# Causal masks in the maximum of VectorE's scan, and one fp32r product per key half for the row of 1/rms

### What is the reference?

```python
def rmsnorm(x, g):
    y = x * lax.rsqrt(jnp.mean(x * x, axis=-1, keepdims=True) + EPS)
    return y * g

def stick_breaking_attention(q, k, v):
    # A[t,s] = sigmoid(z_ts) * prod_{s<j<t} (1 - sigmoid(z_tj)), s < t
    ...
        z = jnp.einsum("bhqd,bhkd->bhqk", q[:, :, i0:kv], k[:, :, :kv]) * scale
        mask = s_pos < t_pos
        log_keep = jnp.where(mask, jax.nn.log_sigmoid(-z), 0.0)
        log_stick = lax.cumsum(log_keep, axis=3, reverse=True) - log_keep
        a = jnp.where(mask, jnp.exp(jax.nn.log_sigmoid(z) + log_stick), 0.0)
        outs.append(jnp.einsum("bhqk,bhkd->bhqd", a, v[:, :, :kv]))
```

### What was edited?

The mask products go, with the bf16 copy of the masks. In place of them the scan, whose second operation was idle, takes the maximum with a stop row that holds 1 where the running product must begin again and 0 elsewhere; it starts from 0 instead of 1. The stop row `pick` lies in the space of `xog` and is made by GpSimd after the last own projection. The last column of `take` is set to zero by GpSimd and no longer written by ScalarE. For the row of 1/rms the high and low parts of 64 tokens are stacked on the 128 partitions, so that one product adds them; VectorE makes one diagonal of 512 columns instead of two.

```diff
@@ -47,6 +47,8 @@
 HKEYS = S - P
 EPS = 1e-6
 MASK = -float(2 ** 17)
+HALF = P // 2
+PICK = HALO + HKEYS
 SCALE = DH ** -0.5
 
 VEC = {}
...
@@ -116,6 +118,7 @@
         consts = sb(ctx, "consts", [P, 3, P])
         consts_b = sb(ctx, "consts_b", [P, 3, P], BF16)
         ident = consts[:, 0, :]
+        unit = consts[:, 1, 0:HALF]
         ones = sb(ctx, "ones", [P, P])
         eps = sb(ctx, "eps", [P, 1])
         with ExitStack() as w:
...
@@ -129,8 +132,9 @@
         root = sb(ctx, "root", [P, TT])
         tmp = sb(ctx, "tmp", [P, TT])
         rstd = sb(ctx, "rstd", [P, TT])
-        rstd_hi = sb(ctx, "rstd_hi", [P, TT], F32R)
-        rstd_lo = sb(ctx, "rstd_lo", [P, TT], F32R)
+        rstd_hi = sb(ctx, "rstd_hi", [P, HT], F32R)
+        rstd_two = sb(ctx, "rstd_two", [P, HT, 2], F32R)
+        sb(ctx, "rstd_pad", [P, HT])
         ones_r = sb(ctx, "ones_r", [P, P], F32R)
         var2 = sb(ctx, "var2", [P, EXT])
         root2 = sb(ctx, "root2", [P, EXT])
...
@@ -149,7 +153,8 @@
         pw = sb(ctx, "pw", [P, 2, D_CONV])
         pool_bd = sb(ctx, "pool_bd", [P, 2, P])
         with ExitStack() as w:
-            diag = sb(w, "diag", [P, 2, HT, P], F32R)
+            diag = sb(w, "diag", [P, HT, 2, HALF], F32R)
+            sb(w, "diag_pad", [P, HT, P])
         sig = sb(ctx, "sig", [P, 2, TAIL])
         conv_u = sb(ctx, "conv_u", [P, 2, TAIL])
         acc = sb(ctx, "acc", [P, 2, 2, EXT])
...
@@ -216,10 +221,11 @@
         with ExitStack() as w:
             xo = sb(w, "xo", [P, KT, EXT])
         x1sq = xog
+        pick = xog[:].rearrange("p k t -> p (k t)")[:, 0:HALO + S]
         down_raw = [down_raw_a[:, 0, :], down_raw_a[:, 1, :], down_raw_b[:, 0, :], down_raw_b[:, 1, :]]
 
         names = """x_high x_low w_high w_low k_step k_ready k_read k_high k_low q_high q_low
-            squared var_ready root_ready rstd_ready ones_rounded diag_ready row_ready row_read ones_set own_scaled own_ready own_read sig_done u_done halo_set conv_ready
+            squared var_ready root_ready rstd_ready ones_rounded diag_ready row_ready row_read const_set own_scaled own_ready own_read sig_done u_done halo_set conv_ready
             pool_mean job_ready z_ready z_read stick_done tr_ready tr_read at_zero
             ln_centred ln_folded ln_squared ln_scaled ln_affine swish_done
             rows_used x1_ready x1_added x1g_done x1_squared sum2_set x1_high x1_low sum2_ready var2_ready root2_ready rstd2_ready
...
@@ -489,10 +495,10 @@
         def _(pool):
             own = Own(pool, "pool_step")
             tt = nc.gpsimd.tensor_tensor
-            nc.gpsimd.memset(eps[:], EPS).then_inc(s["ones_set"], 1)
-            nc.gpsimd.memset(ones[:], 1.0).then_inc(s["ones_set"], 1)
-            nc.gpsimd.memset(q_halo[:], 0.0).then_inc(s["ones_set"], 1)
-            pool.wait_ge(s["ones_set"], 2)
+            nc.gpsimd.memset(eps[:], EPS).then_inc(s["const_set"], 1)
+            nc.gpsimd.memset(ones[:], 1.0).then_inc(s["const_set"], 1)
+            nc.gpsimd.memset(q_halo[:], 0.0).then_inc(s["const_set"], 1)
+            pool.wait_ge(s["const_set"], 2)
             nc.gpsimd.tensor_copy(ones_r[:], ones[:]).then_inc(s["ones_rounded"], 1)
             pool.wait_ge(dma["gains"][0], 16)
             for k in range(KT):
...
@@ -501,7 +507,9 @@
                 nc.gpsimd.tensor_scalar(xog[:, k, :], x_raw[:, at % X_SLOTS, BANK - TAIL:], gains[:, 0, k:k + 1], None,
                                         ALU.mult).then_inc(s["own_scaled"], 1)
             pool.wait_ge(dma["consts"][0], 16)
-            nc.gpsimd.tensor_copy(consts_b[:], consts[:]).then_inc(s["ones_set"], 1)
+            nc.gpsimd.tensor_scalar(consts[:, 1, HALF:], consts[:, 2, HALF:], 1.0 / MASK, None,
+                                    ALU.mult).then_inc(s["const_set"], 1)
+            tt(unit, ident[:, 0:HALF], ident[:, HALF:], ALU.add).then_inc(s["const_set"], 1)
             pool.wait_ge(s["own_scaled"], KT)
 
 
...
@@ -511,7 +519,13 @@
                 tt(k_lo[:, c, cols], kT[:, c, cols], k_hi[:, c, cols].bitcast(F32), ALU.subtract).then_inc(s["k_low"], 1)
 
             pool.wait_ge(s["own_read"], NOWN)
-            pool.wait_ge(s["ones_set"], 3)
+            pool.wait_ge(s["const_set"], 5)
+            nc.gpsimd.memset(pick[:, HALO:PICK], 0.0).then_inc(s["const_set"], 1)
+            nc.gpsimd.tensor_copy(pick[:, PICK:], ident).then_inc(s["const_set"], 1)
+            nc.gpsimd.tensor_copy(pick[:, 1:2], consts[:, 1, P - 2:P - 1]).then_inc(s["const_set"], 1)
+            nc.gpsimd.tensor_scalar(pick[:, 0:1], consts[:, 1, P - 2:P - 1], -1.0, 1.0, ALU.mult,
+                                    ALU.add).then_inc(s["const_set"], 1)
+            nc.gpsimd.memset(take[:, :, S - 1:S], 0.0).then_inc(s["at_zero"], 1)
             for a in range(2):
                 rows = slice(DH * a, DH * (a + 1))
                 nc.gpsimd.tensor_copy(q_halo[rows, :, HALO * a:HALO * (a + 1)],
...
@@ -551,6 +565,8 @@
             tt(sum2[:], acc[:, 0, 0, :], acc[:, 1, 0, :], ALU.add).then_inc(s["ln_folded"], 1)
             pool.wait_ge(s["z_ready"], HEADS)
             nc.gpsimd.memset(aT[:, :, TT - 1, 0:HALO], 0.0).then_inc(s["at_zero"], 1)
+            pool.wait_ge(s["tr_ready"], 2 * (HEADS - 3))
+            nc.gpsimd.memset(take[:, 0, HKEYS - 1:HKEYS], 0.0).then_inc(s["at_zero"], 1)
 
             pool.wait_ge(s["ln_squared"], 2)
             tt(var2[:], ln_sq[:, 0, :], ln_sq[:, 1, :], ALU.add).then_inc(s["ln_folded"], 1)
...
@@ -605,10 +621,8 @@
 
                 pe.wait_ge(s["diag_ready"], h + 1)
                 pe.wait_ge(s["ones_rounded"], 1)
-                for part in range(2):
-                    ins = mm(bank[b], ones_r[:], diag[:, part].rearrange("p t n -> p (t n)"), start=(part == 0),
-                             stop=(part == 1))
-                ins.then_inc(s["row_ready"], 1)
+                mm(bank[b], ones_r[:], diag[:].rearrange("p t c n -> p (t c n)"), start=True,
+                   stop=True).then_inc(s["row_ready"], 1)
 
             for c in range(PAIRS):
                 if c == PAIRS - 1:
...
@@ -670,11 +683,10 @@
                     for n, (queries, keys) in enumerate(((q_hi, k_hi), (q_hi, k_lo), (q_lo, k_hi))):
                         for a in range(2):
                             rows = slice(DH * a, DH * (a + 1))
-                            mm(bank[2 * a + h], queries[rows, p, :], keys[rows, p, cols], start=(n == 0),
-                               stop=(n == 2 and h == 0))
-                for a in range(2):
-                    mm(bank[2 * a + 1][:, BANK - P:], consts_b[:, 0, :], consts_b[:, 1, :],
-                       start=False, stop=True).then_inc(s["z_ready"], 1)
+                            ins = mm(bank[2 * a + h], queries[rows, p, :], keys[rows, p, cols], start=(n == 0),
+                                     stop=(n == 2))
+                            if n == 2 and h == 1:
+                                ins.then_inc(s["z_ready"], 1)
 
             def halo_scores():
 
...
@@ -682,14 +694,14 @@
                 pe.wait_ge(s["z_read"], HEADS)
                 for h, n in ((0, BANK), (1, HKEYS - BANK)):
                     for p in range(PAIRS):
-                        mm(bank[h][HROWS * p:HROWS * (p + 1), 0:n], q_halo[:, p, :],
-                           kT[:, p, h * BANK:h * BANK + n], start=True, stop=(h == 0))
-                mm(bank[1][:, HKEYS - BANK - P:HKEYS - BANK], consts_b[:, 0, :], consts_b[:, 2, :],
-                   start=False, stop=True).then_inc(s["z_ready"], 1)
+                        ins = mm(bank[h][HROWS * p:HROWS * (p + 1), 0:n], q_halo[:, p, :],
+                                 kT[:, p, h * BANK:h * BANK + n], start=True, stop=True)
+                ins.then_inc(s["z_ready"], 1)
 
             def transposes(u):
 
                 pe.wait_ge(s["stick_done"], u + 1)
+                pe.wait_ge(s["at_zero"], 1 if u < HEADS else 3)
                 for h in range(2):
                     n = 2 * u + h
                     if n >= 2:
...
@@ -727,7 +739,7 @@
                 wait_job_read(pe, name)
                 if p == 0:
                     pe.wait_ge(s["tr_read"], 2 * (HEADS + 1))
-                    pe.wait_ge(s["at_zero"], 1)
+                    pe.wait_ge(s["at_zero"], 2)
                     wait_job_read_out(pe, "V5")
                     wait_job_read_out(pe, "V6")
                 for t in range(TT):
...
@@ -966,7 +978,7 @@
                 if u >= 2:
                     act.wait_ge(s["stick_done"], u - 1)
                 z = psum[:, b:b + 2, :].rearrange("p b n -> p (b n)")[:, 0:n]
-                A(take[:, u % 4, 0:n], z, ACT.Sigmoid, scale=SCALE)
+                A(take[:, u % 4, 0:n - 1], z[:, 0:n - 1], ACT.Sigmoid, scale=SCALE)
                 A(keep[:, u % 2, 0:n], z, ACT.Sigmoid, scale=-SCALE).then_inc(s["z_read"], 1)
 
             def transposed_out(u):
...
@@ -1186,12 +1198,16 @@
                 inverse_root(var[:, cols], root[:, cols], tmp[:, cols], rstd[:, cols],
```

(28 more changed lines are left out.)

### Where does the old version spend its time?

The page is one execution under the profiler, slowest core; times in us unless marked ns, Lnnn a source line. Parts: engine busy times, 40 slices in busy tenths (PEclk is TensorE's granted clock), DMA queues, the critical chain, the costliest instruction groups (busy, mean ns, idle before and its releaser), DMA issues.

```text
span 267.6 us, 4217 instructions; the slowest of 8 cores (266.7 to 267.6 us)
## 1 busy us (share of the span) xinstructions
PE 260.2 (97%) x1662; PEld 227.3 (85%) x1662; DVE 184.4 (69%) x318; ACT 141.4 (53%) x224; POOL 31.3 (12%) x46
## 2 busy tenths in 40 slices
PE   8899999999999999999999999999999999999991
PEld 8788888899977877878889999889889988999980
DVE  1766434696799999985200559497886896878863
ACT  3766374835015657738720753492664357545733
POOL 1104400547080000030000030000000000000000
PEclk9999999999999999999999999999999999999997
DMA  5999999979411424209999599918999999994002
GB/s 123 314 250 258 297 290 323 337 237 320 127 48 38 152 78 154 83 6 271 283 336 320 206 309 311 300 32 239 317 312 334 317 324 335 338 309 158 0 0 78
DMA packets 19043, 59.29 MB, mean 222 GB/s; under 512 B 2000, under 2 KB 4432, under 8 KB 18384
## 3 DMA queue, kind: packets, MB, share of 16 engines
q1 hardware_dynamic: 18736, 58.75, 70.7%
q10 hardware_dynamic: 288, 0.27, 0.3%
HBM read 58.49 MB, written 0.52 MB: 221 GB/s over the span
## 4 chain that ended last, share of the span: by engine, by line
PE 95%; DMA 2%; ACT 1%; issue 0%; DVE 0%; SPq 0%; DVEq 0%; ACTq 0%
PE psum L571 39%; PE psum L577 16%; PE psum L809 15%; PE psum L641 7%; PE psum L778 6%; PE psum L699 3%; PE psum L738 3%; PE psum L673 2%; DMA x_raw<-in_xT 2%; PE psum L838 1%; PE psum L685 1%; PE psum L720 0%; PE psum L609 0%; PE psum L874 0%; PE psum L676 0%
## 5 line engine op out<-in xcount | busy, mean ns | idle before, releaser
L1297 DVE TENSOR_TENSOR val_lo<-val_raw,val_hi 128x1024 fp32r<-128x1024 f32 (+1 forms) x24 | 26.0, 1132 | 25.7 <-ACT val_hi L1062 25.7
L809 PE MATMUL psum<-x1g,gate_w 128*128 128x130 f32 x352 | 41.3, 276 | 0.0
L809 PEld LDWEIGHTS psum<-x1g,gate_w 128*128 128x128 f32 x352 | 40.6, 191 | 0.4
L571 PE MATMUL psum<-w_hi,x_hi 128*128 128x512 f32 x64 | 26.2, 409 | 0.0
L577 PE MATMUL psum<-x_hi,w_hi 128*128 128x512 f32 x64 | 24.6, 392 | 0.7 <-ACT x_hi L913 0.7
L571 PE MATMUL psum<-w_hi,x_lo 128*128 128x512 f32 x64 | 25.1, 392 | 0.0
L571 PE MATMUL psum<-w_lo,x_hi 128*128 128x512 f32 x64 | 25.0, 390 | 0.0
L577 PE MATMUL psum<-x_lo,w_hi 128*128 128x512 f32 x64 | 25.0, 390 | 0.0
L577 PE MATMUL psum<-x_hi,w_lo 128*128 128x512 f32 x64 | 24.9, 390 | 0.0
L1062 ACT ACTIVATE val_hi<-val_raw 128x1024 fp32r<-128x1024 f32 (+1 forms) x24 | 21.6, 976 | 0.0
L1271 DVE TENSOR_TENSOR_SCAN keep<-keep 128x1024 f32<-128x1024 f32 (+1 forms) x9 | 20.3, 2254 | 0.2 <-ACT keep L970 0.2
(11 more groups left out here) (176 smaller groups left out, 510.3 us busy)
## 6 DMA issues: line engine op xcount, KB each, us to landing
gate_w<-in_gate_w SPq DMA_DIRECT2D x22, 512.0 KB, 10.6
val_raw<-in_val_w SPq DMA_DIRECT2D x5, 2048.0 KB, 14.3
own_w<-in_own_w SPq DMA_DIRECT2D x10, 512.0 KB, 15.6
down_raw_a<-in_down_w SPq DMA_DIRECT2D x10, 512.0 KB, 6.6
down_raw_b<-in_down_w SPq DMA_DIRECT2D x10, 512.0 KB, 8.1
x_raw<-in_xT SPq DMA_DIRECT2D x16, 256.0 KB, 7.5
wk_raw<-in_wk SPq DMA_DIRECT2D x8, 256.0 KB, 8.0
xn_a<-in_xn SPq DMA_DIRECT2D x4, 512.0 KB, 8.3
```

The source lines that it names most:

```text
L571: ins = mm(dst, lhs[a], rhs[b], start=(first and n == 0), stop=(last and n == 2), **check)
L809: ins = mm(bank[4 + m % 2][:, i * 256:i * 256 + EXT], gate_w[:, (f + i) % TT, k, :], x1g[:, k, :], start=(k == 0 and i == 0), stop=(k == K ...
L1297: tt(val_lo[:, k, 0:n], val_raw[:, g % 2, k, 0:n], val_hi[:, k, 0:n].bitcast(F32), ALU.subtract).then_inc(s["val_low"], 1)
```

### How long did it take before?

| | |
|---|---|
| time, median of 3 | 270.65 us (270.08 to 270.74) |
| span of the profiled execution | 267.6 us (cores 266.7 to 267.6) |
| TensorE | 260.2 us busy, 97% |
| VectorE | 184.4 us, 69% |
| ScalarE | 141.4 us, 53% |
| GpSimd | 31.3 us, 12% |
| chain that ended last | PE 95%, DMA 2%, ACT 1% |
| scan, 128x1024, 9 of them with one of 896 | 20.3 us, 2254 ns each |
| cast of the masks to bf16 on GpSimd, 128x384 | 0.50 us |
| pooling work on GpSimd | from 73.37 to 80.35 us |

### What happened to the run time?

About level: a run takes 0.23% less time than it did.

| | before | changed |
|---|---|---|
| time, median of 22 executions each | 270.38 us | 269.85 us |
| ratio, 95% interval | | 0.9977 (0.9966 to 0.9987) |
| span of the profiled execution | 267.6 us | 267.4 us |
| VectorE's scan, 128x1024 | 2254 ns | 2254 ns |
| GpSimd busy | 31.3 us | 33.5 us |

What follows compares the result with a forecast made beforehand. The prediction took TensorE to bound the kernel, with work in 97% of the span. Row products 0.45 us plus masks 0.2 and 0.1 gave 0.75, less 0.45 for GpSimd's stop row: net 0.3, so 270.35 us, range 269.6 to 271.1.

Steps and rivals of the forecast that it cites:

- the row of 1/rms: TensorE, own chain: one 512-column product fewer per key half, 2 x 0.23 = 0.45 us saved, counted in full.
- the masks behind the fourth score block: TensorE after the fourth score block: its own mask pair saves 0.2 us and the halo rows' mask about 0.1.
- the price of GpSimd's stop row: GpSimd before the pooling work: an estimated 1.5 us of filling costs VectorE about 0.45 us before its first scan.
- the masks of the first three score blocks: TensorE: their savings become a longer wait at the fourth score block, which VectorE's pace sets.
- The premise: Fourth score block, kernel before: it already waits 0.2 us for ScalarE's sigmoid, which waits for VectorE.
- The size of a mask: Last score to first value product: 0.42 us against an ordinary 0.23, so 0.2 per block, about 0.1 for the halo.
- The scan: VectorE: the scan keeps its two streams and its 2.28 us is expected unchanged.
- the way to a slower kernel that was named: VectorE: maximum costs each scan 0.3 us more, four scans delay the fourth block 1.2 us; 271.5 us, slower chance 0.12.
- The shorter diagonal: VectorE: the shorter diagonal saves about 0.3 us per half, where nothing waits for it.

### Why the prediction came out as it did

**The outcome.** The forecast was 0.3 us less than the 270.65 us of three early executions, so 270.35 us, and a change that can't be told from noise. The measured ratio is 0.9977 (0.9966 to 0.9987), 269.85 us against 270.38, inside the stated range, near its lower end of 269.6, and on the right side. But the interval leaves out 1: the gain, 0.62 us by the ratio, is clear of noise and about twice the forecast one. Two terms of the sum were too large, with opposite signs: the masks behind the fourth score block by 0.2 us, the price of GpSimd's stop row by 0.38 us. That they partly cancelled is luck.

**The main cause** of the gain is the row of 1/rms, one TensorE product of 512 columns instead of two per key half: 0.49 us of TensorE's time. With this part of the change alone the kernel took 269.36 us against 269.97, ratio 0.998 (0.9971 to 0.9988); the whole change had 0.9977. The two stages with a row product became 0.26 and 0.23 us shorter (44.17 to 43.91 and 20.17 to 19.94), 0.49 us in all. The forecast had 0.45 for it, from 0.23 us between starts, and that step was right.

**The masks.** The forecast said that the masks of the first three score blocks would turn into a wait at the fourth, as VectorE sets its time. That was right for the changed kernel: TensorE waits 0.30 us there for ScalarE's sigmoid, which waits for VectorE, and with the masks moved alone (269.8 us against 269.97, ratio 0.9991, 0.9983 to 1.0) the stretch from the first value product to that block took 30.45 us, where it had taken 30.38 before. With GpSimd's pooling work held back, so that VectorE was early enough, the stretch took 30.08 us, and 30.38 in the kernel before with the same hold: only then the three masks are to be seen, 0.10 us each. The premise was wrong: the forecast took the 0.2 us that the weight load of this block waits in the kernel before for a wait for VectorE. With the pooling work held back the load still idles 0.17 us, with the sigmoid long done, and the kernel before gains nothing (ratio 1.0001). VectorE was just in time there: an estimate from the stages (30.45 less the 0.14 by which the first scan came later is 30.31, against 30.38) gives it 0.07 us to spare.

**The size of a mask** was wrong. The forecast took 0.42 us between the last score product and the first value product, less the 0.23 of an ordinary step, and put a mask pair at 0.2 and that of the halo at 0.1. Without the mask 0.33 us are left, so a pair is worth 0.09. The step is long where score products, which use half of the rows, are followed by value products, with or without a mask. Behind the fourth block 0.10 us arrived from its own masks and that of the halo (15.68 to 15.61 and 15.99 to 15.96), not 0.3.

**GpSimd's stop row** was wrong as well. The forecast held that every microsecond that GpSimd works takes a share of VectorE's, and charged 0.45 us for 1.5 us of filling. GpSimd worked 1.9 us on it, and VectorE's first scan came 0.14 us later (10.06 to 10.20 us after the first value product), the fourth block 0.07. The fill itself took next to nothing from VectorE: with the pooling work held back, VectorE's product for the low part of the queries and the 18 taps behind it (the convolution steps ahead of the first scan) took 0.69 and 4.88 us in the changed kernel, with the stop row beside them, and 0.69 and 4.85 in the kernel before, without it. The harm comes from the pooling work, twelve GpSimd instructions, and the stop row only pushed it back. Before, two of them met the low part of the queries (1.10 us) and ten the taps (7.85 us), together 3.4 us over the undisturbed 0.69 and 4.88; in the changed kernel all twelve met the taps (8.39 us), 3.5 over.

I first put the small cost down to the memset, which reads nothing. With a fill that reads and takes 2.45 us the kernel kept its ratio, 0.9977, and the first scan came 0.64 us sooner, of which 0.51 were lost again before the second; that account fell. What the starts show in its place is a lockstep: while the pooling work runs, one tap starts with each of its instructions, every 0.48 to 0.55 us (0.69 and 0.74 beside the two long ones) where it is 0.27 alone. The price follows the length of each pooling instruction. Whether the same pooling work in fewer and longer instructions would cost more or less was not tried.

**The scan** keeps its 2254 ns with the maximum, as forecast, so the way to a slower kernel that was named (271.5 us) had no ground. On the chain of two operations for each element the Trainium skill, "DVE: opcode table, instruction layouts, handler registers and perf-mode slots", section "Datapath and trigger behaviour", says that the built-in scan runs at half throughput as its result goes back to an earlier stage. The trace agrees nearly: 2.28 us for 1024 columns, against 1.22 for the product of 1023, which is no scan.

**The shorter diagonal** was to save VectorE 0.3 us per half and saved 0.02 (1.69 to 1.67 us), because four steps on four columns come every 0.2 us and take back what the second product of 512 columns had cost. Nothing waited for it, so this miss had no price.

**The sum as measured:** 0.49 for the row, 0.07 lost up to the fourth block, 0.10 won behind it, makes 0.52 us. The ratio says 0.62 us (0.35 to 0.92). The 0.1 between them is within the noise, and the stages don't show where it would come from: the last one, with the same work, is 0.11 us shorter but scatters by 0.25 from kernel to kernel.

### What carries over to other kernels?

A product saved on the busiest engine counts in full only up to the next place where that engine meets one that is just in time; count the savings ahead of that place apart from those behind it. A short wait of a weight load isn't proof that the engine waits: see whether the products behind it stand still too. To size a small instruction at a change of shape, take off the step that the same change has without it, not the ordinary step. Moving helper work in time moves its harm with it: in this kernel holding it back won 0.37 us at one block and lost 0.30 at the next, and a scan that came 0.64 us sooner brought the block behind it 0.12.

### What did the runs show of the hardware?

- A GpSimd product of 64x130 that takes 0.46 us took 2.53 when a VectorE scan of 2.28 us with two operands in SBUF had started at the same time (both at 82.04 us); the scan kept its length. The Trainium skill, "SBUF — State Buffer", section "SBUF: two separate sides", says that a VectorE instruction with two SBUF inputs and a GpSimd one that reads SBUF share a port by an exclusive lock, and that the one that comes second is fully blocked. These rows agree.
- Against short VectorE instructions the engines take turns. Taps of 128x130, 4.88 us for 18 alone (0.27 us from start to start), took 8.39 us beside twelve GpSimd pooling products: each tap started with one of them, 0.48 to 0.55 us apart beside products of 0.41 to 0.47 us, 0.69 and 0.74 beside those of 0.67.
- A GpSimd product of one operand in SBUF, 128x896, that ran from 73.15 to 75.60 us did nearly no harm. VectorE's low part of the queries, with two operands in SBUF, started in it and took 0.87 us (0.69 alone), and the four taps behind kept their 0.27. This row doesn't agree with a lock held for the whole instruction, and the measurement decides here. I had not expected that; which property of the instruction makes it so (one operand or two, or its slow pace) stays open.
